# A signal for each bank of the normalised attention output, and a wait for each bank in the next pair

## The edit

`s_on` is raised once per bank, three times per pair, by the multiplication of that bank; each multiplication waits for its own bank's reciprocal instead of all three. In the next pair the PV matmuls wait for a bank at its first head (0, 3 and 6, in the first two steps) instead of waiting for all banks at head 0. `out_tr` still waits for the third bank.

```diff
+def on_count(m, i):
+    return 4 + 3 * (m - 1) + i + 1
...
     def out_tr(m):
         _, mb = take(0, "s_olat", m + 4)
-        pe.wait_ge(s["s_on"], m + 4)
+        pe.wait_ge(s["s_on"], on_count(m, 2))
...
-            if i == 2:
-                pe.wait_ge(s["s_on"], p + 4)
-                if p == 0:
-                    pe.wait_ge(s["s_prodc_act"], 24)
+            if i == 2 and p == 0:
+                pe.wait_ge(s["s_on"], 4)
+                pe.wait_ge(s["s_prodc_act"], 24)
             pe.wait_ge(s["s_P"], u + 1)
             for j in range(4):
                 h = 4 * hh + j
+                if i < 4 and p and h in (0, 3, 6):
+                    pe.wait_ge(s["s_on"], on_count(p, h // 3))
...
         banks = ((0, 3), (3, 3), (6, 2))
+        sums = []
         for i, (h0, n) in enumerate(banks):
             ins = dve.reciprocal(...)
-        own.sig(ins)
-        own.wait()
+            sums.append(own.sig(ins))
         for i, (h0, n) in enumerate(banks):
             o3 = bank[O0 + i][:, 0:n * 129].rearrange("p (h e) -> p h e", e=129)
-            ins = dve.tensor_tensor(t.oln[:, h0:h0 + n, :], o3[:, :, 0:128], ..., ALU.mult)
-        ins.then_inc(s["s_on"], 1)
+            own.wait(sums[i])
+            dve.tensor_tensor(t.oln[:, h0:h0 + n, :], o3[:, :, 0:128], ..., ALU.mult).then_inc(s["s_on"], 1)
```

More of the change, by code:

```diff
@@ L1244, in out_norm @@
         banks = ((0, 3), (3, 3), (6, 2))
+        sums = []
         for i, (h0, n) in enumerate(banks):
             ins = dve.reciprocal(t.rL[:, h0:h0 + n].unsqueeze(2), bank[O0 + i][:, 0:n * 129].rearrange("p (h e) -> p h e", e=129)[:, :, 128:129])
-        own.sig(ins)
-        own.wait()
+            sums.append(own.sig(ins))
         for i, (h0, n) in enumerate(banks):
             o3 = bank[O0 + i][:, 0:n * 129].rearrange("p (h e) -> p h e", e=129)
-            ins = dve.tensor_tensor(t.oln[:, h0:h0 + n, :], o3[:, :, 0:128], t.rL[:, h0:h0 + n].unsqueeze(2).to_broadcast([128, n, 128]), ALU.mult)
-        ins.then_inc(s["s_on"], 1)
+            own.wait(sums[i])
+            dve.tensor_tensor(t.oln[:, h0:h0 + n, :], o3[:, :, 0:128], t.rL[:, h0:h0 + n].unsqueeze(2).to_broadcast([128, n, 128]),
+                              ALU.mult).then_inc(s["s_on"], 1)
     def olatT_evict(m):
```

## The program it belongs to

```python
s = (einsum('bqhr,bkr->bhqk', q_lat, ckv) + einsum('bqhe,bke->bhqk', q_rope, krope)) * ATTN_SCALE
p = softmax(where(mask, s, NEG_INF), axis=-1)
o_lat = einsum('bhqk,bkr->bqhr', p, ckv)
o_mla = einsum('bthr,rhv->bthv', o_lat, w_uv).reshape(B, T, MLA_W)
mix   = einsum('btc,cd->btd', concatenate([y_lru, o_mla], -1), w_out)
x     = x + rms_norm(mix, g_post_mix)
```

## Where the time went without the edit

| | |
|---|---|
| median of 3 runs | 1722.92 us (1718.07 to 1806.28) |
| profiled execution: its own time, its span | 1731.35 us, 1729.6 us |
| TensorE busy (matmul) | 1350.0 us, 78% |
| ScalarE busy | 852.6 us, 49% |
| VectorE busy | 592.4 us, 34% |
| GpSimd busy | 229.0 us, 13% |
| share of the chain that ended last: TensorE, DMA, issue, VectorE, ScalarE | 55%, 12%, 11%, 9%, 9% |

### Profiler output for the unedited kernel

How to read it: one execution, slowest core, us unless ns; L and a number is a source line. 1 busy time by engine, 2 the same in 40 slices (tenths; PEclk the granted TensorE clock), 3 DMA queues, 4 the chain that set the end, 5 groups by cost and what they waited for, 6 DMA issues and landing times.

```text
span 1729.6 us, 34806 instructions; the slowest of 8 cores (1704.8 to 1729.6 us)
## 1 busy us (share of the span) xinstructions
PE 1350.0 (78%) x11635; PEld 1007.7 (58%) x11792; DVE 592.4 (34%) x1267; ACT 852.6 (49%) x1846; POOL 229.0 (13%) x253
## 2 busy tenths in 40 slices
PE   3567745687678868997998798979997898899865
PEld 1445633466456646674766576747674676657653
DVE  3324144225523362444244324342324224331211
ACT  3356543335353545464546555656565646566110
POOL 2112110220021003100300030003000210003020
PEclk9768967889899989998999999989999999999957
DMA  7989999464334424542444244314432343316655
GB/s 196 127 87 123 121 108 165 119 166 159 102 119 155 138 87 142 167 130 76 155 157 131 80 140 149 113 66 147 147 115 81 110 134 99 114 42 151 211 197 193
DMA packets 96410, 225.69 MB, mean 130 GB/s; under 512 B 40560, under 2 KB 47344, under 8 KB 95728
## 3 DMA queue, kind: packets, MB, share of 16 engines
q1 hardware_dynamic: 73904, 199.16, 36.6%
q0 software_dynamic: 22336, 24.30, 12.8%
HBM read 235.99 MB, written 28.52 MB: 153 GB/s over the span
## 4 chain that ended last, share of the span: by engine, by line
PE 55%; DMA 12%; issue 11%; DVE 9%; ACT 9%; SPq 1%; ACTq 0%; DVEq 0%; POOL 0%; POOLq 0%
PE bank L742 14%; PE bank L760 10%; PE bank L657 6%; PE bank L674 5%; PE bank L656 4%; DMA wr<-wff_bf 4%; PE bankM L581 3%; PE bankM L515 3%; DMA w_out_lru<-w_out 3%; ACT rl L1022 2%; DMA stg_in<-w_in 2%; PE bankM L579 2%; DVE xc L1145 2%; DMA x<-xp_all 1%; DVE ff_sb L1382 1%
## 5 line engine op out<-in xcount | busy, mean ns | idle before, releaser
L984 ACT ACTIVATE PT<-bank 128x512 bf16<-128x512 f32 x576 | 337.3, 596 | 278.2 <-PE bank L657 223.1
L742 PE MATMUL bank<-xn2T,wr 128*128 128x256 bf16 (+1 forms) x2304 | 283.2, 282 | 60.0 <-ACT rl L1022 39.6
L760 PE MATMUL bank<-wr,hid 128*128 128x256 bf16 x2176 | 285.0, 278 | 36.6 <-DMA wr<-wff_bf 15.5
L742 PEld LDWEIGHTS bank<-xn2T,wr 128*128 128x128 bf16 x2304 | 223.3, 104 | 98.8 <-issue 72.9
L674 PEld LDWEIGHTS bank<-V,PT 128*128 128x128 bf16 x2176 | 173.3, 101 | 153.5 <-issue 44.4
L760 PEld LDWEIGHTS bank<-wr,hid 128*128 128x128 bf16 x2176 | 207.0, 100 | 74.8 <-issue 47.1
L674 PE MATMUL bank<-V,PT 128*128 128x129 bf16 x2176 | 219.3, 226 | 23.2 <-DVE oln L1251 21.7
L657 PE MATMUL bank<-qrT,krT 128*128 128x512 bf16 x544 | 214.4, 394 | 17.0 <-ACT PT L984 5.1
L1464 POOL TENSOR_TENSOR hid<-rl 128x512 bf16<-128x512 f32 (+1 forms) x144 | 147.7, 1026 | 426.7 <-ACT rl L1022 426.5
L1022 ACT ACTIVATE rl<-bank 128x512 f32<-128x512 f32 (+1 forms) x144 | 82.6, 573 | 228.8 <-PE bank L742 228.8
L656 PE MATMUL bank<-qlatT,KT 128*128 128x512 bf16 x395 | 156.4, 396 | 30.4 <-ACT PT L984 26.9
(11 more groups left out here) (177 smaller groups left out, 1814.4 us busy)
## 6 DMA issues: line engine op xcount, KB each, us to landing
wr<-wff_bf SPq DMA_DIRECT2D x288, 512.0 KB, 3.8
x_in<-xp_all SPq DMA_DIRECT2D x33, 512.0 KB, 3.8
wff_bf<-w_ffn POOLq DMA_DIRECT2D x16, 1024.0 KB, 16.2
x<-xp_all SPq DMA_DIRECT2D x16, 512.0 KB, 4.5
y_own<-ff_sb SPq DMA_DIRECT2D x16, 512.0 KB, 2.8
stg_in<-w_in SPq DMA_DIRECT2D x8, 720.0 KB, 5.4
V<-cckv POOLq DMA_DIRECT2D x16, 256.0 KB, 7.5
ckv_p<-kv_f SPq DMA_DIRECT2D x33, 64.0 KB, 1.6
```

The source lines that it names most:

```text
L742: ins = pe.matmul(bank[F][:, f2 * n:(f2 + 1) * n], t.wr[c % 3][:, ch, f2 * 128:(f2 + 1) * 128], t.xn2T[:, ch, 0:n], start=ch == 0, stop=ch ...
L760: ins = pe.matmul(bank[F][:, tt * 256:(tt + 1) * 256], t.hid[:, fc, tt * 128:(tt + 1) * 128], t.wr[c % 3][:, fc % 8, :], start=fc == 0 and ...
L984: act.activation(t.PT[u % 3][:, 0:n], src, AF.Exp, scale=ATTN_SCALE).then_inc(s["s_P"], 1)
```

## Measured

Change in run time: -0.46%.

The changed kernel takes 0.9954 of the time before, 95% interval [0.9938, 0.9970]: 0.46% faster, which is 7.9 us of 1722.92 (0.0046 x 1722.92). Its median is 1717.92 us over 22 runs, against 1723.85 us for 22 runs of the kernel before. Some executions of either kernel run with the cores of one or both dies at a lower clock and take longer; the ratio leaves them out, the medians do not. The profiled execution took 1712.31 us with a span of 1710.6 us on the slowest core.

What follows compares the result with a forecast made beforehand. It took TensorE's waits for VectorE's normalisation at five seams as the limit: 2 to 3 us gained, 0.1 at each of two transpose waits, under 1 lost. It forecast 1719.5 us, 3.4 under the median, between 1711 and 1728.

Steps and rivals of the forecast that it cites:

- Where it acts: Five TensorE waits at the PV matmuls (L674), 21.7 us: PV could start 0.9 us earlier; other seams gain nothing.
- What the start alone is worth: PV matmuls stay under the normalisation, transposes still need all three banks: 0.4 to 0.6 us at 5 seams, 2 to 3 us.
- 0.2 at the transposes: The two waits at L570 may gain 0.1 us each from the earlier first multiplication.
- the added waits: About three more TensorE waits per pair, mostly long satisfied: a cost under 1 us in all.
- The clock: After the wait, keeping the clock up would return a further microsecond or so per seam; little expected, wait over 3 us.
- VectorE's half: VectorE's earlier first multiplication was credited only at the two L570 waits, perhaps 0.1 us each.
- The feared stop between the banks: TensorE starts PV earlier, stops again for second bank and transposes; 2 to 3 us a seam slower, near 1733; slower 0.01.

## Afterwards

### Why the prediction was right in direction and small in size

The forecast was 1719.5 us, 3.4 us under the median, within 2%; measured were 7.9 us less (ratio 0.9954), a median of 1717.92 us. The main cause is that TensorE, which stood waiting at five seams between two pairs until VectorE had normalised the outputs, now resumes with its PV matmuls (the weights times the values, L674) 1.03 us earlier, and runs for less time at the lower of its two clock levels in the stretches that follow. The five stretches from these seams (before pairs 7, 9, 11, 13 and 15) to the next one became 7.75 us shorter (459.35 to 451.6, medians of eight cores). Some 2 to 3 us of this is the earlier start itself: with idle matmuls put into the waits of both kernels, so that no core is at the lower clock right behind a seam, the change is worth 1.95 us (2.5 us without pair 7, where the clock later in the stretch differs). The other 5 to 6 us is clock.

- **Where it acts: right.** Five PV waits were to shrink by about 0.9 us each. They shrank from 21.7 to 16.5 us, 1.04 us each, and the stretches without such a wait sum to 354.95 us before and after.
- **What the start alone is worth: right in the sum.** I argued that the transposes, which need all three banks, stand close behind PV, so that 0.4 to 0.6 us a seam stays, 2 to 3 us in all. Measured are the 1.95 to 2.5 us above. At pairs 7 and 9 the transposes start 0.6 us earlier. The other three seams do not look like the one I read, for there score and PV steps come first, and the transposes start 0.9 to 1.0 us earlier; that the sum came out is in part luck. The terms that the prediction names add up to 1.2 to 3.2 us (2 to 3, and 0.2 at the transposes, less up to 1 for the added waits), and its 3.4 lies a little above them.
- **The clock: the step that was sized wrong.** I saw the half rate after the pause (0.63 us for a matmul that takes 0.38) and expected little back from it because "the wait stays over 3 us". At pair 15 it fell to 2.59 us, and the clock came back 2.7 us after PV's start instead of 5.5. At pair 7 it stayed at 3.4 us, and on five of eight cores the time at the lower clock behind the seam still halved. At pairs 9, 11 and 13 (waits of 3.2 to 3.6 us) it did not shrink, as expected. What I did not look at is the second place with the lower clock, 18 to 35 us behind the seam after other waits: of the 9.4 us less that TensorE spends at the lower level (48.6 to 39.2 us, mean of eight cores), 6.0 are there and 3.4 right behind the seams. The term expected to be near nothing is 5 to 6 us.
- **What the clock is worth by itself.** Idle matmuls in the waits of the kernel before, with PV starting when it did, took 10.55 us from its stretches and 7.4 us from its time; the same in the changed kernel took another 4.75 us from the stretches. With five idle matmuls put into each wait, so that only the pause is shorter and PV starts as late as before, the stretches fall by 5.35 us, at pairs 7 and 15 alone (3.3 and 2.7).
- **A check from the granted clock.** Half of those 9.4 us is 4.7, near the 5 to 6 us above. The Trainium skill (TensorE: Matmul & The Clock Gate, section "HAM oscillation — how this bites in real kernels") puts the cost of the lower clock at half of the time spent there; between these two kernels that fits roughly. Between the kernel before and the one with its waits filled it does not: the time at the lower level falls by 27.7 us (48.6 to 20.9), half of that is 13.9, and the stretches fall by 10.55.
- **VectorE's half: right to give it little.** With the signals and reciprocal waits split but TensorE still waiting for all banks, the ratio was 1.0014 [0.9992, 1.0036] and the five stretches summed to 459.4 us, as before.
- **The feared stop between the banks** is there (four PV matmuls take 0.73 us instead of 0.59), and costs less than the start gains.

What stays open: how much clock a seam gives back. A pause shorter by the same amount brought 2.3 to 2.9 us at pairs 7 and 15 and 0.7 to 1.05 us at 9, 11 and 13. With only the pause shortened, at those three pairs the time at the lower clock behind the seam fell and later in the stretch it rose; why the later one moves is not shown. Each kernel has one traced execution, so the share of a single seam may differ in others; the kernel with VectorE's half alone, whose waits are within 0.15 us of those before, has 48.2 us at the lower level in sum, against 48.6. Nor was a wait for the first bank alone tried, so the share of each of the three signals is not known.

### What to carry to other kernels

When TensorE waits in the middle of dense work, read the matmuls behind the wait as well as the wait: if the same matmul takes 0.63 us there and 0.38 us before, shortening the wait can be worth more than its length (here 2.3 to 2.9 us for 1.03 us at two seams, and 0.7 to 1.05 us at three). Then read the granted clock up to the next seam, since part of the gain or loss can lie there. Measure that part by itself with idle matmuls into a free bank, sized from the wait in the trace; they also show what is left to win. And read the order of the program at every seam, since the consumer that limits one seam may stand further back at the next.

### What the runs showed of the hardware that was not expected

- A pause of nearly the same length ended in either clock, on all eight cores alike: 2.59 us at pair 15 of the changed kernel left TensorE at the lower level for another 2.7 us, while 2.61 us behind five idle matmuls left it at the full one.
- Clock saved behind one wait can come or go behind a later one. With the waits of the kernel before filled, the time at the lower level right behind the seams went from 31.1 us to nothing, and 16 to 37 us behind them it rose from 17.5 to 20.9 us.
- Filling a wait of up to 4.7 us with idle matmuls moved PV's start after the reciprocals by less than 0.2 us at any of the five seams (2.01 to 2.19 us on one core, against 2.01 to 2.10 on the eight cores before) and took no time from the other engines: VectorE and ScalarE are busy for 23.36 and 55.62 us in the last stretch, against 23.35 and 55.58.
